# Moving the five z blocks of each head group behind the recurrence steps, in a one-core decoder trunk

## The chip, the cores and the metric

The kernel runs on one core of a Trainium2 chip. The metric is the device time of one execution in microseconds (us). The median of three executions of the kernel before is 2424.11 us (2422.55 to 2426.43).

## The reference, cut to what matters

The program is one inference step of a two-layer trunk: a retention mixer, then a gated DeltaNet mixer, each followed by a mixture-of-experts half. There are 512 prompt tokens and 8 x 4 sample tokens, with D = 1024. Only the DeltaNet mixer is touched:

```python
def _deltanet_mixer(h, s0, buf, w_in, conv_w, a_log, dt_bias, norm_g, w_out):
    p = h @ w_in
    qkv, buf_new = _causal_conv(p[..., :DN_CONV_CH], buf, conv_w)
    qkv = jax.nn.silu(qkv).astype(F32)
    z = p[..., DN_CONV_CH:DN_CONV_CH + DN_VW]
    ...
    o, s = _gated_delta_chunked(q, k, v, g, beta, s0.astype(F32))
    o = _rms_norm(o, norm_g) * jax.nn.silu(z.astype(F32).reshape(B, L, DN_V_HEADS, DN_DV))
    return o.reshape(B, L, DN_VW).astype(h.dtype) @ w_out, s.astype(s0.dtype), buf_new.astype(buf.dtype)
```

`_gated_delta_chunked` goes through the tokens in chunks: in each it builds a lower triangular matrix of the products of the keys, solves with it, and updates a state S that the next chunk reads. The gate z is needed only at the end of a chunk, where the normed output is multiplied by silu(z).

## The kernel before, in words

`delta` does the DeltaNet mixer in four groups of four value heads. A group has 21 *units*, numbered U = 21 g + r. Units r = 0 to 15 project v, q and k: each is 8 matmuls of 128x272 (two units make one block of 128 channels over all 544 tokens). After a block's second unit, ScalarE (ACT) copies it out of the bank, VectorE (DVE) convolves it with four instructions (`convolve`, L1771 and L1773), and ACT takes the silu. Units r = 16 to 20 project z: four of 8 matmuls of 128x512 for the four prompt chunks (L1275), and one of 32 matmuls of 32x128 for the sample tokens (L1269). For each, ACT takes the silu (L1526, L1530) and GpSimd (POOL) multiplies by the norm's gain (L1688, L1691). The float32 matmuls run as two passes, so the trace counts 16 where the program has 8.

The recurrence of a group is a list of 81 to 83 *steps* made by `group(g)`. Those named below are: SA, the first step, which transposes the sample tokens' rows (L1418); A1, AD, A3, A5, which for each chunk of 128 tokens (x = 4 g + i) normalise keys, make decays and multiply keys by keys (L1294, L1310); L0, X and P, the levels of the triangular solve (X is L1367, P is L1377); S1, S2, S3, the sample tokens' state update (L1455, L1465, L1476), with the states coming from and going to memory; C1 to C5, the chunk chain through the state S (L1317 to L1353; C5 transposes the finished output, L1353, and multiplies by z on DVE, L1857). Step AM (only in the last group) is a quarter of a modulation product, 8 matmuls of 32x128 (L184); there are 32 of them for eight 2 MB blocks of weights, which come through the same ring of three weight slots as the projections.

`schedule()` writes out one order of all these items, and each engine, and the DMA queue of SP, walks through that one order and issues its own part of each item. Each engine is strictly in order, so an item placed early holds whatever stands behind it. The order before: 16 units of group 0; then, for each group g, two z units and one matmul of group g, after which the steps of group g stand merged evenly with the other z matmuls of group g and the 16 projection units of group g + 1. In the last group the three z units left are spread over the first quarter of the steps and the 32 AM items over the stretch from 0.30 to 0.98 of them. `merge` places item i of a list of n at (i + 0.5)/n unless it is given places.

Of the kernel before, what the change touches and what calls it, by code (L numbers as in the profile page):

```python
# [23 lines left out]
KD = D // P  # L24
# [994 lines left out]
def delta(core, t, masks):  # L1019
# [9 lines left out]
    G = HEADS  # L1029
    UN = 21  # L1030
# [3 lines left out]
    with Stage(core, "dn") as st:  # L1034
# [10 lines left out]
        u, S = st.sb("u", [P, 4, P]), st.sb("S", [P, 4, P])  # L1045
# [26 lines left out]
        def a_steps(x):  # L1072
            return [(n, x) for n in ("A1", "AD", "A3", "A5")]

        def b_steps(p):
            out = [("L0", p)]
            for l in range(1, 5):
                out += [("X", p, l), ("P", p, l)]
            return out + [("X5", p), ("P5", p), ("X6", p), ("P6", p)]

        def c_steps(g):

            x = NC * g
            out = [("CV", x), ("C2", x), ("C3", x)]
            for i in range(1, NC):
                out += [("CV", x + i), ("C1", x + i), ("C4", x + i - 1), ("C2", x + i), ("C5", x + i - 1), ("C3", x + i)]
            return out + [("C4", x + NC - 1), ("C5", x + NC - 1)]

        def s_state(g, hp):
            return [("S1", g, hp), ("S2", g, hp), ("S3", g, (hp, 0)), ("S3", g, (hp, 1))]  # L1090
# [5 lines left out]
        def conv_steps(g):  # L1096
            return [("CO", g, n) for n in range(len(conv_rows(g)))]
# [4 lines left out]
        def merge(*lists, at={}):  # L1102

            keyed = []
            for n, a in enumerate(lists):
                places = at.get(n, [(i + 0.5) / len(a) for i in range(len(a))])
                keyed += [(place, n, v) for place, v in zip(places, a)]
            return [v for _, _, v in sorted(keyed, key=lambda k: k[0])]

        def group(g):  # L1110

            x = NC * g
            out = [("SA", g)] + merge([("SB", g), ("SX", g), ("SP", g), ("S1", g, 0)], a_steps(x) + a_steps(x + 1), conv_steps(g),
                                      at={0: (0.15, 0.4, 0.65, 0.9), 2: (0.0, 0.35, 0.7)})
            out += merge(b_steps(2 * g), a_steps(x + 2) + a_steps(x + 3), s_state(g, 0)[1:],
                         s_state(g, 1) + [("SO", g), ("SN", g), ("SE", g)],
                         at={2: (0.05, 0.12, 0.2), 3: (0.55, 0.65, 0.72, 0.8, 0.86, 0.92, 0.98)})
            c = c_steps(g)
            return out + merge(b_steps(2 * g + 1), c[:10]) + c[10:]

        HEAD = 2
        LAST = [("AM", n, part) for n in range(16, 24) for part in range(4)]

        def schedule():

            first = [0] + [UN * g + 16 for g in range(G)] + [UN * G]
            for g in range(G + 1):
                mm = [("mm", U, k) for U in range(first[g], first[g + 1]) for k in range(KD)]
                if g == 0:
                    yield from mm  # L1130
                elif g < G:
                    yield from mm[:HEAD * KD]
                    yield from merge(group(g - 1), mm[HEAD * KD:])
                else:
                    yield from mm[:HEAD * KD]
                    rest = mm[HEAD * KD:]
                    yield from merge(group(g - 1), rest, LAST, at={1: [0.25 * (i + 0.5) / len(rest) for i in range(len(rest))],
                                                                   2: [0.3 + 0.68 * (i + 0.5) / len(LAST) for i in range(len(LAST))]})

        def unit(U):  # L1140

# [1886 lines left out]
```

How the kernel before makes its waits and increments, by code:

```python
    def __call__(self, ins):  # L72
        self.mark(ins)
        self.eng.wait_ge(self.sem, self.n)
# [57 lines left out]
    def load(self, sp, last):  # L132
        while self.loaded <= last:
            w = self.loaded
            free = self.blocks[w - RING][0] if w >= RING else None
            if free:
                sp.wait_ge(*free)
            for chunks, cols, src in self.blocks[w][1]:
                sp.dma_start(self.ring[:, w % RING, chunks, cols], src).then_inc(self.landed[w % RING], 16)
            self.loaded += 1
# [1 line left out]
    def bias_in(self, sp, n, to=None):  # L143
        l, col = n // (MODW // W), W * (n % (MODW // W))
        if to is None:
            if n > 4:
                sp.wait_ge(self.ada_out, 16 * (n - 4))
            to = self.res[:]
        src = self.dram["b_ada"][l, col:col + W].rearrange("(j o c) -> j o c", j=4, o=1).broadcast_to([4, NS, P])
        sp.dma_start(to, src).then_inc(self.ada_bias, 16)
# [1 line left out]
    def modulation_out(self, sp, n, src=None):  # L153
        l, col = n // (MODW // W), W * (n % (MODW // W))
        sp.wait_ge(self.ada_kept, n + 1)
        src = self.res[:] if src is None else src
        to = self.dram["mod"][:, l * MODW + col:l * MODW + col + W].rearrange("r (j c) -> j r c", j=4)
        sp.dma_start(to, src).then_inc(self.ada_out, 16)
# [17 lines left out]
    def modulate(self, pe, n, bank, part=None):  # L177
# [1 line left out]
        w = self.ada_w[n]  # L179
        if not part:
            pe.wait_ge(*self.arrival(w))
        for k in range(KD) if part is None else range(2 * part, 2 * part + 2):
```

## Time and profile before

| | |
|---|---|
| median of three executions | 2424.11 us |
| profiled execution, its own time | 2426.43 us |
| its span in the trace | 2424.6 us |
| TensorE (PE) busy, whole span | 1989.9 us, 82% |
| VectorE busy | 806.3 us, 33% |
| ScalarE busy | 398.3 us, 16% |
| GpSimd busy | 355.0 us, 15% |
| granted TensorE clock, whole span | 0.899 |
| `delta`, from its first projection to its last C5 | 1205.4 to 1957.9 us |

How to read it: the span is what the trace covers, and the profiled execution's own time is 1.8 us longer. A clock of 1.00 is full speed; 0.5 is half. Inside `delta` the groups can be told apart in the trace by the SA step: SA stands at 1281.1, 1455.2, 1626.8 and 1800.8 us.

### The profile page before, as it was taken

How to read it: one execution, taken by the hardware profiler on the slowest of the kernel's cores; microseconds unless marked ns; L12 is line 12 of the kernel's file. 1: busy time of each engine (PE TensorE's matmuls, PEld its weight loads, DVE VectorE, ACT ScalarE, POOL GpSimd, SP SyncE). 2: the span in 40 equal slices, each digit the busy share in tenths (PEclk: the TensorE clock that was granted, in tenths of full speed). 3: DMA queues.
4: the chain of work that ended last, by engine and by line, in shares of the span. 5: the costliest groups of instructions: out<-in, count | busy, mean ns of one | idle time of the engine just before them, and what ended most of it. 6: DMA issues, size and time to landing. Idle time of an engine off the chain costs nothing. (4 is left out here: it accounts for less than half of the span.)

```text
span 2424.6 us, 33227 instructions
## 1 busy us (share of the span) xinstructions
PE 1989.9 (82%) x13493; PEld 1103.3 (46%) x13493; DVE 806.3 (33%) x1666; ACT 398.3 (16%) x882; POOL 355.0 (15%) x478
## 2 busy tenths in 40 slices
PE   4999898998779949993599989898996869849980
PEld 3443343343324434442575666665754634424430
DVE  0022222222413330005334645646544413320007
ACT  1100010010000002113123223233231100001110
POOL 0101001001102211003203103112021002301004
PEclk8999999999979959996599989999996889869995
DMA  9523442514161059989522212212224581049974
GB/s 325 198 90 114 177 143 89 200 44 165 48 227 63 35 190 328 348 305 325 173 81 93 77 57 87 81 53 89 77 63 143 180 260 52 37 171 329 342 277 166
DMA packets 221210, 381.84 MB, mean 157 GB/s; under 512 B 17133, under 2 KB 88437, under 8 KB 221046
## 3 DMA queue, kind: packets, MB, share of 16 engines
q1 hardware_dynamic: 213970, 354.20, 42.2%
q0 software_dynamic: 7104, 25.69, 2.9%
q8 instruction: 101, 1.65, 0.3%
q14 instruction: 35, 0.29, 0.0%
HBM read 305.23 MB, written 74.63 MB: 157 GB/s over the span
## 5 line engine op out<-in xcount | busy, mean ns | idle before, releaser
L544 PE MATMUL bank<-ring,hT 128*128 128x512 f32 x768 | 344.2, 599 | 5.5 <-POOL ret_v L688 4.4
L1278 PE MATMUL bank<-hT,ring 128*128 128x272 f32 x1024 | 290.8, 422 | 1.3 <-PEq L879 1.3
L2219 PE MATMUL bank<-ring,exp_xT 128*128 128x512 f32 x512 | 231.3, 605 | 15.7 <-issue 12.0
L544 PEld LDWEIGHTS bank<-ring,hT 128*128 128x128 f32 x768 | 143.8, 191 | 191.4 <-issue 183.9
L1278 PEld LDWEIGHTS bank<-hT,ring 128*128 128x128 f32 x1024 | 190.9, 199 | 49.0 <-issue 14.9
L2797 PE MATMUL bank<-ring,oT 128*128 128x512 f32 x384 | 174.2, 615 | 13.4 <-DMA oT<-oT_spill 12.8
L2219 PEld LDWEIGHTS bank<-ring,exp_xT 128*128 128x128 f32 x512 | 96.2, 193 | 131.3 <-issue 126.2
L2797 PEld LDWEIGHTS bank<-ring,oT 128*128 128x128 f32 x384 | 75.3, 198 | 107.6 <-issue 94.5
L1275 PE MATMUL bank<-ring,hT 128*128 128x512 f32 x256 | 117.8, 606 | 0.0
L2238 PE MATMUL bank<-ring,exp_aT 128*128 128x512 f32 x256 | 115.4, 593 | 1.6 <-ACT exp_aT L2273 1.6
L2308 DVE TENSOR_TENSOR exp_a<-bank,exp_sg 128x256 f32<-128x256 f32 x32 | 13.6, 425 | 273.8 <-ACT exp_sg L2291 273.8
L815 DVE SCALAR_TENSOR_TENSOR ret_Ss<-ret_Ss,ret_sdec,bank 128x512 f32<-128x512 f32 x64 | 45.0, 745 | 152.2 <-PE bank L611 152.2
L611 PE MATMUL bank<-ret_v,ret_kds 128*128 128x512 f32 x128 | 72.1, 691 | 19.3 <-POOL ret_kds L712 17.2
L1773 DVE SCALAR_TENSOR_TENSOR dn_y<-dn_pre,dn_conv,dn_y 128x568 f32<-128x568 f32 x96 | 77.8, 810 | 3.4
L1275 PEld LDWEIGHTS bank<-ring,hT 128*128 128x128 f32 x256 | 48.0, 194 | 50.5 <-issue 49.3
L2238 PEld LDWEIGHTS bank<-ring,exp_aT 128*128 128x128 f32 x256 | 46.3, 190 | 49.0 <-issue 46.9
L603 PE MATMUL bank<-ret_Ss,ret_qds 128*32 128x512 f32 x128 | 38.0, 676 | 35.1 <-DMA ret_Ss<-in_state_ret_dram 32.9
L184 PE MATMUL bank<-ring,cT 128*32 128x128 f32 x1536 | 62.5, 316 | 5.3 <-DMA ring<-in_w_ada_dram 5.3
L746 DVE TENSOR_TENSOR ret_turned<-bank,ret_cos 128x512 f32<-128x512 f32 (+1 forms) x20 | 13.8, 689 | 153.9 <-PE bank L544 153.8
L2265 DVE COPY exp_y<-bank 128x512 f32<-128x512 f32 x32 | 22.1, 692 | 110.5 <-PE bank L2238 110.5
L389 ACT ACTIVATE hT<-bank 128x512 f32<-128x512 f32 (+1 forms) x30 | 14.4, 530 | 270.5 <-PE bank L379 270.5
L1695 POOL COPY dn_conv<-dn_pre 128x3 f32<-128x3 f32 x32 | 6.0, 186 | 348.5 <-DVE dn_y L1773 348.5
(441 smaller groups left out, 2574.7 us busy)
## 6 DMA issues: line engine op xcount, KB each, us to landing
ring<-in_moe_w_gu_dram SPq DMA_DIRECT2D x32, 2048.0 KB, 9.1
ring<-in_w_ada_dram SPq DMA_DIRECT2D x24, 2048.0 KB, 8.9
ring<-in_moe_w_down_dram SPq DMA_DIRECT2D x32, 1024.0 KB, 11.4
ring<-in_ret_w_in_dram SPq DMA_DIRECT2D x8, 2048.0 KB, 13.2
ret_Ss<-in_state_ret_dram SPq DMA_DIRECT2D x32, 512.0 KB, 3.7
out_dram<-ret_Ss SPq DMA_DIRECT2D x32, 512.0 KB, 3.2
expert_outputs<-exp_y SPq DMA_DIRECT2D x32, 512.0 KB, 4.4
ring<-in_dn_w_in_dram SPq DMA_DIRECT2D x8, 2048.0 KB, 8.6
```

The lines of the kernel that those rows point to most:

```text
L184: last = pe.matmul(bank[NS * j:NS * (j + 1), 0:P], self.cT[:, k, :], self.ring[:, w % RING, k, P * j:P * (j + 1)], start=(k == 0), stop=(k ...
L544: last = pe.matmul(ps[u % 2][:, :], core.hT[:, k, tok(t)], core.ring[:, w % RING, k, :], start=(k == 0), stop=(k == KD - 1))
L603: last = pe.matmul(o[NS * j:NS * (j + 1), :], qds[:, a, b, :], Ss[:, n % 2, a, :], start=(b < 2), stop=(b >= DECB - 2), skip_group_check=True)
L611: last = pe.matmul(ps[2 + a][:, :], kds[:, n % 2, a * P:(a + 1) * P], v[:, h % 2, NPT, :], start=True, stop=True)
L815: dve.scalar_tensor_tensor(Ss[:, y % 2, a, :], Ss[:, y % 2, a, :], sdec[:, 1, h:h + 1], ps[2 + a][:, :], ALU.mult, ALU.add).then_inc(s["ss ...
L1275: mm = pe.matmul(ps[U % 2][:, :], core.hT[:, k, tok(c)], core.ring[:, w % RING, k, :], start=(k == 0), stop=(k == KD - 1))
L1278: mm = pe.matmul(ps[U % 2][:, 0:HALF], core.ring[:, w % RING, k, c * P:(c + 1) * P], core.hT[:, k, half * HALF:(half + 1) * HALF], start=( ...
L1773: ins = dve.scalar_tensor_tensor(y[:, 0:n], pre[:, F % 2, k:k + n], t.conv[:, ch, k:k + 1], y[:, 0:n], ALU.mult, ALU.add)
L2219: last = pe.matmul(ps[v][:, :], xT[:, v, k, :], wgu[v][:, k, :], start=(k == 0), stop=(k == KD - 1))
L2238: last = pe.matmul(ps[2 + c][:, :], aT[:, v, k, :], wdn[v][:, k, c * W:(c + 1) * W], start=(k == 0), stop=(k == 1))
L2265: eng.tensor_copy(y[:, v, W:D], ps[3][:, :]).then_inc(s["y_kept_dve"], 1)
L2797: last = pe.matmul(ps[2 * (t % 2) + c][0:rows(t), :], oT[:, k, tok(t)], blocks[2 * (k // KD) + c][:, k % KD, :], start=(k == 0), stop=(k = ...
```

## The change

The table of first units and the places given to `merge` go away. The projection units of a group are now projected in one piece: first 16 units merged evenly with the steps of the group before, then the five z units as a tail behind the last of these steps. Group 0 has all its 21 units ahead of any step. The last group has no projection left beside it, and its 32 AM items are merged evenly over all its steps.

```diff
-        HEAD = 2
         LAST = [("AM", n, part) for n in range(16, 24) for part in range(4)]
 
         def schedule():
 
-            first = [0] + [UN * g + 16 for g in range(G)] + [UN * G]
             for g in range(G + 1):
-                mm = [("mm", U, k) for U in range(first[g], first[g + 1]) for k in range(KD)]
-                if g == 0:
-                    yield from mm
-                elif g < G:
-                    yield from mm[:HEAD * KD]
-                    yield from merge(group(g - 1), mm[HEAD * KD:])
-                else:
-                    yield from mm[:HEAD * KD]
-                    rest = mm[HEAD * KD:]
-                    yield from merge(group(g - 1), rest, LAST, at={1: [0.25 * (i + 0.5) / len(rest) for i in range(len(rest))],
-                                                                   2: [0.3 + 0.68 * (i + 0.5) / len(LAST) for i in range(len(LAST))]})
+                steps = group(g - 1) if g else []
+                if g == G:
+                    steps = merge(steps, LAST)
+                mm = [("mm", UN * g + u, k) for u in range(UN) for k in range(KD)] if g < G else []
+                tail = 5 * KD if steps else len(mm)
+                yield from merge(steps, mm[:len(mm) - tail]) if steps and mm else steps
+                yield from mm[len(mm) - tail:] if mm else []
```

Lines below the change stand six lower in the changed file, so L1275 there is L1269, L1278 is L1272, L1353 is L1347, and so on.

On TensorE, at the border between the first and the second group, this stands in a row before (L1353 is the last C5 of a group, L1275 a z matmul, L1418 to L1425 step SA, L1294 step A1):

```order
L1353 MATMUL bank<-ident,dn_ob 128x128 x4
L1278 MATMUL bank<-hT,ring 128x272
L1275 MATMUL bank<-ring,hT 128x512 x17
L1418 MATMUL bank<-ident,dn_qr 32x128 x4
L1420 MATMUL bank<-ident,dn_qr 32x128 x4
L1423 MATMUL bank<-ident,dn_va 32x128 x4
L1425 MATMUL bank<-dn_qr 32x64 x4
L1275 MATMUL bank<-ring,hT 128x512 x2
L1490 MATMUL bank<-ident,dn_conv 27x128 x4
L1275 MATMUL bank<-ring,hT 128x512 x2
L1294 MATMUL bank<-ident,dn_qr 128x128 x4
L1275 MATMUL bank<-ring,hT 128x512 x7
```

And now:

```order
L1347 MATMUL bank<-ident,dn_ob 128x128 x4
L1272 MATMUL bank<-hT,ring 128x272
L1269 MATMUL bank<-ring,hT 128x512 x32
L1263 MATMUL bank<-ring,hT 32x128 x32
L1272 MATMUL bank<-hT,ring 128x272
L1412 MATMUL bank<-ident,dn_qr 32x128 x4
L1414 MATMUL bank<-ident,dn_qr 32x128 x4
L1417 MATMUL bank<-ident,dn_va 32x128 x4
L1419 MATMUL bank<-dn_qr 32x64 x4
L1272 MATMUL bank<-hT,ring 128x272
L1484 MATMUL bank<-ident,dn_conv 27x128 x4
L1272 MATMUL bank<-hT,ring 128x272 x2
```

All 32 prompt matmuls of z and the sample unit have come to stand ahead of SA, and what stands between the first steps is the next group's small matmuls.

On TensorE in the last group, from steps A5 and A1 of the second chunk to the first level of the solve, before (L1269 is the sample unit of z, L1476 step S3, L1377 step P):

```order
L1455 MATMUL bank<-dn_SS,dn_km 32x128 x32
L1310 MATMUL bank<-dn_qr 128x256 x2
L1465 MATMUL bank<-dn_Rvs,dn_TTs 32x128 x2
L1294 MATMUL bank<-ident,dn_qr 128x128 x4
L1367 MATMUL bank<-dn_TT,dn_A 32x32 x32
L1269 MATMUL bank<-ring,hT 32x128 x32
L1476 MATMUL bank<-dn_ue,dn_kds 128x512 x2
L1377 MATMUL bank<-dn_X,dn_T 32x32 x32
```

And now (L184 is an AM item):

```order
L1449 MATMUL bank<-dn_SS,dn_km 32x128 x32
L1304 MATMUL bank<-dn_qr 128x256 x2
L184 MATMUL bank<-ring,cT 32x128 x8
L1459 MATMUL bank<-dn_Rvs,dn_TTs 32x128 x2
L1288 MATMUL bank<-ident,dn_qr 128x128 x4
L184 MATMUL bank<-ring,cT 32x128 x8
L1361 MATMUL bank<-dn_TT,dn_A 32x32 x32
L1470 MATMUL bank<-dn_ue,dn_kds 128x512 x2
L184 MATMUL bank<-ring,cT 32x128 x8
L1371 MATMUL bank<-dn_X,dn_T 32x32 x32
```

The z matmuls have left the last group, and single AM items have come between its first steps.

## Rows read from the trace of the kernel before

**Rows 1.** Windows: engines' busy us, granted clock, DMA share, four groups of steps.
```profile
core 0: us, PE busy (x) PEld busy (x) DVE busy (x) ACT busy (x) POOL busy (x), PEclk, DMA share, GB/s
1281.00:1438.00 157.00, 139.67 (x1960) 102.38 (x1960) 91.67 (x221) 50.15 (x124) 29.30 (x48) 0.96 0.23 69
1455.00:1610.00 155.00, 141.59 (x1968) 102.86 (x1968) 91.90 (x221) 51.87 (x126) 29.43 (x48) 0.95 0.23 71
1627.00:1786.00 159.00, 143.31 (x1963) 104.09 (x1956) 91.69 (x221) 50.27 (x125) 29.08 (x48) 0.94 0.23 69
1801.00:1832.00 31.00, 26.14 (x308) 15.97 (x302) 13.94 (x37) 15.71 (x32) 15.67 (x21) 0.89 0.10 24
1832.00:1957.00 125.00, 88.02 (x1918) 64.94 (x1915) 59.14 (x164) 20.23 (x48) 10.69 (x13) 0.76 0.56 187
```

**Rows 2.** TensorE's timeline, first group: start, us, instruction, passes, idle before and releaser.
```profile
1205.38 61.22 PE L1278 MATMUL bank<-hT,ring 128*128 128x272 f32 x256 [1.27 <-PEq L879]
1266.44 14.75 PE L1275 MATMUL bank<-ring,hT 128*128 128x512 f32 x34
1281.12 0.42 PE L1418 MATMUL bank<-ident,dn_qr 128*32 128x128 f32 x8
...
1299.63 1.93 PE L1269 MATMUL bank<-ring,hT 128*32 128x128 f32 x64
...
1310.57 1.13 PE L1476 MATMUL bank<-dn_ue,dn_kds 32*128 32x512 f32 x4
...
1331.15 1.95 PE L1455 MATMUL bank<-dn_SS,dn_km 128*32 128x128 f32 x64 [2.02 <-issue]
...
1437.81 0.66 PE L1353 MATMUL bank<-ident,dn_ob 128*128 128x128 f32 x4 [2.92 <-DVE dn_ob L1857]
```

**Rows 3.** TensorE's waits in the first group of steps: us, times, longest.
```profile
PE bank L1353 <- DVE dn_ob L1857: 6.5, 4, 2.9
PE bank L1476 <- DVE dn_ue L1953: 5.8, 3, 3.6
```

**Rows 4.** VectorE's timeline, first group, steps A1 and A5 of two chunks.
```profile
1287.27 0.69 DVE L1788 TENSOR_REDUCE dn_ss<-dn_sq 128x4 f32<-128x512 f32 x1 [4.60 <-ACT dn_sq L1567]
...
1295.67 0.69 DVE L1814 TENSOR_TENSOR dn_att<-bank,dn_E 128x512 f32<-128x512 f32 x1 [2.60 <-PE bank L1310]
...
1298.45 0.69 DVE L1788 TENSOR_REDUCE dn_ss<-dn_sq 128x4 f32<-128x512 f32 x1 [1.50 <-ACT dn_sq L1567]
...
1304.62 0.69 DVE L1814 TENSOR_TENSOR dn_att<-bank,dn_E 128x512 f32<-128x512 f32 x1 [2.36 <-POOL dn_E L1719]
```

**Rows 5.** TensorE's timeline, third group: four passes of a unit behind a wait.
```profile
1691.58 2.18 PE L1278 MATMUL bank<-hT,ring 128*128 128x272 f32 x4
```

**Rows 6.** TensorE's timeline, last group: SA, S3, S1, last C5.
```profile
1800.83 0.43 PE L1418 MATMUL bank<-ident,dn_qr 128*32 128x128 f32 x8
...
1831.69 1.13 PE L1476 MATMUL bank<-dn_ue,dn_kds 32*128 32x512 f32 x4
...
1855.62 3.38 PE L1455 MATMUL bank<-dn_SS,dn_km 128*32 128x128 f32 x64 [6.09 <-DMA dn_SS<-in_state_dn_dram]
...
1956.79 1.11 PE L1353 MATMUL bank<-ident,dn_ob 128*128 128x128 f32 x4 [4.75 <-DVE dn_ob L1857]
```

**Rows 7.** TensorE's wait for the sample states in the last group.
```profile
PE bank L1455 <- DMA dn_SS<-in_state_dn_dram: 6.1, 1, 6.1
```

**Rows 8.** GpSimd's timeline, last group: a z multiply ahead of step A3.
```profile
1819.66 1.28 POOL L1688 TENSOR_TENSOR dn_z<-dn_z,dn_ng 128x512 f32<-128x512 f32 x1 [2.46 <-ACT dn_z L1526]
1820.90 1.04 POOL L1716 TENSOR_TENSOR dn_A<-dn_E,dn_a 128x512 f32<-128x512 f32 x1
```

**Rows 9.** VectorE's timeline, last group: the last of A3's scalars, second chunk.
```profile
1817.63 0.16 DVE L1803 SCALAR_TENSOR_TENSOR dn_bk<-dn_a,dn_eG 128x4 f32<-128x4 f32 x1
```

**Rows 10.** SP's queue: the last weight load of the stage.
```profile
1949.44 0.51 SPq L140 DMA_DIRECT2D ring<-in_dn_w_out_dram  x1
```

**Rows 11.** The page's DMA issues: count, KB each, median us to landing.
```profile
ring<-in_w_ada_dram SPq DMA_DIRECT2D x24, 2048.0 KB, 8.9
```

## The prediction, made before the changed kernel ran

> **What bounds the kernel now.** I read the 40 slices of the page first, to see in which part TensorE is not full, then the windows over `delta`, one for each group of steps, then TensorE's waits inside two of these windows, and last the timelines. The chain that ended last tells nothing here: it ends in the final stage, far behind the change. In the windows the reader is to see that TensorE is nearly full in the first three groups and not in the last [rows 1]: idle in groups 1 to 3 is 157.0 - 139.7 = 17.3, 155.0 - 141.6 = 13.4 and 159.0 - 143.3 = 15.7 us, 46.4 us together; in the last group it is 4.9 + 37.0 = 41.9 us, with the clock at 0.76. No other engine is full: VectorE has 91.7 us of 157. So in groups 1 to 3 time is made of TensorE's work plus short waits in a dependent chain (VectorE's last product before C5, the operand of S3 [rows 3]), and projection matmuls are what TensorE does while that chain runs. In the last group the chain itself sets the time.
>
> **What the change does to TensorE.** It removes and adds no matmul. It moves them, so the sum is one of waits. Prices per item: 34 passes of a z matmul took 14.75 us, 0.434 each, 0.868 for a matmul; the sample unit of z took 1.93; 256 passes of a small unit took 61.22 us, 0.478 for a matmul [rows 2].
>
> *Ahead of group 1.* Before, 17 z matmuls stand there (14.75 us); now 32, the sample unit and one small matmul: 27.8 + 1.93 + 0.48 = 30.2 us. No step is there to run beside them. SA of the first group comes 30.2 - 14.75 = **15.4 us later**. This term is sure to 1 us: the engines behind (one silu and one POOL multiply per z unit of 6.9 us) are much shorter than a unit.
>
> *Groups 1 to 3.* The 15.4 us more of z in each border are 15.4 us less of cover among the steps before it. If all of the steps' time were TensorE's, the stretch of steps would shrink by the same 15.4 us and nothing would be lost; if the chain set it, all 15.4 us would be lost. I split the stretch at the first S3.
>
> From SA to S3, 1281.12 to 1310.57, 29.45 us [rows 2]: before, 15 z matmuls, the sample unit and 11 small matmuls fill it (13.0 + 1.93 + 5.3 = 20.2 us); now 28 small ones (13.4). 6.8 us of cover go. What is late then? The chain on VectorE: from the first A1 reduction at 1287.27 to the second chunk's A5 product at 1304.62 is 17.35 us, in which 2.60 + 1.50 us were waits for TensorE [rows 4] that shorten; 13.25 stay. The first reduction comes at SA + 6.15 before; with three small matmuls ahead of it in place of four z ones (1.4 for 3.5 us) it comes at about SA + 4.1. One convolution now stands between A3 and A5 on VectorE (its unit is no longer behind the z units), 3 us, half of it beside the POOL wait of 2.36 [rows 4]: 1.5. From A5 to S3 it is 1310.57 - 1304.62 = 5.95 us. Sum 4.1 + 13.25 + 1.5 + 5.95 = 24.8, and I take 26, as the new order has more places to wait: of the 6.8 us, 3.5 come back and 3.3 are lost. Bounds: 0 and 6.8.
>
> From S3 to the last C5, 127.2 us [rows 2]: 116 small matmuls before, 98 now, 18 x 0.478 = 8.6 us of cover go. Part of this stretch is set by the chain already: the sample states go out and come back by DMA between S3 and the next S1 (1310.57 to 1331.15, ending in a wait [rows 2]), and S3 and C5 wait 5.8 and 6.5 us for VectorE [rows 3]. There the wait grows by what the filler shrinks. The last group does the same steps, with far less filler and no convolutions, in 1956.79 - 1831.69 = 125.1 us [rows 6], at the low clock; so the floor isn't far below 127.2. I take 5 us back and 3.6 lost. Bounds: 0 and 8.6.
>
> So each group loses 3.3 + 3.6 = 6.9 us, between 0 and 15.4; three groups **20.7 us** (0 to 46).
>
> *The last group.* SA comes with z already done. Before, SA to S3 took 30.9 us [rows 6], with three costs that go: POOL waited for z's silu and multiplied z before A3, so the scalars done at 1817.8 were used only at 1820.90 [rows 8, 9], 3.1 us on the chain; the z matmuls ahead of the first A1, 1 us; the sample unit of z stood between X and S3, 3.3 us at the low clock, where two AM items of 0.65 us now stand near it. 7.4 us, less what slower matmuls take when TensorE has less to do: I take 5.4. Behind S3, 24 AM items stand where 32 did, but the chain sets the time there: 1.5 us. The other way goes the last weight load: its AM item now stands behind the last C3 and C4 and not before them, so the load issued at 1949.44 [rows 10] goes 3 to 4 us later and lies closer to the stores and loads that the next stage waits for: 0.5 us. Together **-6.4 us**. Bounds: -15.8 (all z work comes out of the span) and +2 (it gives nothing and the late load shows).
>
> The AM items are early enough in no case to wait for weights: the first two blocks are loaded before the z tail ends, and an AM block now has an eighth of the steps, some 18 us, against the 8.9 us of a 2 MB load [rows 11].
>
> *The sum.* 15.4 + 20.7 - 6.4 = +29.7 us. Against the profiled execution's own 2426.43 that is 2456.1; the median shown lies 2.3 us below that execution, so 2453.8, **2454 us**.
>
> **A rule weighed.** After waits TensorE runs slow for a time: four passes took 2.18 us at 1691.58 [rows 5] where four at 0.239 are 0.96. The mean clock in groups 1 to 3 is 0.96, 0.95 and 0.94 [rows 1]. The Trainium skill, page Perfetto Trace Analysis, section Matmul Optimizations, says that TensorE scales its power with use, so that matmuls should be run back to back in batches. By that rule the change is good: z now runs in batches of five units. By the rows a batch alone gives nothing, since the slow spells lie behind waits inside the steps, and the change puts more waits there. It is a rival below.
>
> **The rivals.**
>
> *Work is work (no change).* All cover comes back: TensorE is full in the steps, the groups shrink by 15.4 us each, and the last group by the whole z work. 15.4 + 0 - 15.8 = 0: 2424 us. For it: TensorE is busy 139.7 of 157 us [rows 1], so most steps find their operand ready. Against: the 46.4 us of waits, which stand in every group.
>
> *The chain is everything (much slower).* No step comes sooner: 15.4 + 3 x 15.4 + 0 = +61.6, 2486 us. For it: the last group's 125.1 us against 127.2. Against: that group had the low clock, which hides how short the chain is at the full one.
>
> *The last group pays for all (faster).* The place is the last group, and the mechanism the granted clock: 0.76 over 125 us is 30 us given up, and 0.89 over 31 another 3.4 [rows 1]. AM spread evenly and waits made even might lift it, and the 6.1 us wait for the states [rows 7] shrink, as weight loads are less crowded. To decide, the gain must pass the 36.1 us of the two other terms; with half of the 33 us more than my 6.4, and groups 1 to 3 losing only 2 us each, it is 15.4 + 6 - 6.4 - 16.5 - 6.1 = -7.6: 2416 us. The batching rule gives the same sign: the clock of groups 1 to 3 at 1.00 would return 0.04 x 157 + 0.05 x 155 + 0.06 x 159 = 23.6 us. Against both: less filler has gone with a lower clock in every window.
>
> **How the numbers follow.** The forecast (each group loses some, 2437 to 2475) has 0.70; work is work 0.11; the chain is everything (2475 to 2490) 0.11; the last group pays 0.08. The range takes the forecast's own 2437 to 2475 and goes towards the no-change case and a little into the chain case: 2429 to 2479. No change from which a measurement could tell it (0.2%, 4.8 us) is half of the second case and a little of the others: 0.08. Faster is the fourth case, 0.08. Slower is what is left, 0.84.
>
> **What would show it.** SA of the first group at 1296.5, not 1281.1 (first term). In each window from SA to the last C5 idle time of TensorE up from 13 to 17 us to some 20 to 25, most of it at S3 and C5, and the distance from SA to SA up from 172 to 174 us to about 180 (second term). The last group, SA to last C5, near 150 us, not 156, with S3 at SA + 25 (third term). I am wrong if SA to SA stays at 172 to 174 us, or reaches 185; if the clock of groups 1 to 3 falls under 0.90, which would add a cost that I put at almost nothing; or if the last group gets under 130 us.

## The result: 2490 us, slower by 2.6%

| | before | after |
|---|---|---|
| median | 2425.3 us (4 executions) | 2490.5 us (2487.5 to 2493.2, 4 executions) |
| ratio to before | | 1.0264, interval 1.0238 to 1.029 |
| profiled execution, its own time | 2426.4 us | 2488.7 us |
| its span | 2424.6 us | 2486.9 us |

The prediction said 2454 us, in 2429 to 2479. The direction was right and the size was not: +65 us came where +30 were expected, and 2490 lies above the range.

### The profile after

These are windows of the changed kernel's trace: busy us of each engine, then the granted clock, the DMA share and GB/s. Each group of steps (SA to the last C5) is followed by the border behind it; the last line is the last group.

```profile
core 0: us, PE busy (x) PEld busy (x) DVE busy (x) ACT busy (x) POOL busy (x), PEclk, DMA share, GB/s
1297.50:1458.30 160.80, 132.73 (x1862) 97.58 (x1862) 90.58 (x221) 46.37 (x119) 25.37 (x45) 0.89 0.22 68
1458.30:1491.00 32.70, 32.70 (x136) 15.42 (x136) 2.94 (x4) 4.26 (x10) 5.52 (x7) 0.95 0.23 73
1491.00:1647.60 156.60, 131.77 (x1870) 96.91 (x1869) 90.44 (x221) 47.35 (x121) 26.15 (x45) 0.90 0.23 70
1647.60:1680.20 32.60, 32.56 (x139) 15.85 (x139) 2.95 (x4) 4.36 (x10) 5.58 (x7) 0.95 0.24 73
1680.20:1840.60 160.40, 132.42 (x1862) 97.45 (x1861) 90.60 (x221) 46.38 (x119) 25.35 (x45) 0.89 0.22 68
1840.60:1872.60 32.00, 31.97 (x134) 15.20 (x138) 2.94 (x4) 3.98 (x9) 5.11 (x6) 0.95 0.24 79
1872.60:2017.00 144.40, 99.95 (x2137) 73.93 (x2129) 72.72 (x201) 29.65 (x73) 23.19 (x32) 0.77 0.47 158
```

Set against [rows 1]: each border has 32 us of solid TensorE work, as the change intends, but the steps have not shrunk. They were 156.7, 154.5 and 158.4 us long and are 160.8, 156.6 and 160.4. (With nothing changed in them, such a stretch differs by up to some 3 us between profiled executions: the first was 156.7 us in the kernel before and 159.8 in e14 below, which touches only the last group.) In the first group TensorE has some 100 passes fewer (x1862, not x1960), yet its idle time in the three groups rose from 13-17 to 25-28 us and the granted clock fell from 0.94-0.96 to 0.89-0.90.

Where the 62.3 us between the two spans lie, with the start of the first projection (1.6 us later in this execution) set apart:

| stretch | before | after | difference | predicted |
|---|---|---|---|---|
| start of the stage | 1205.4 | 1207.0 | +1.6 | 0 |
| first projection to the first SA | 75.7 | 90.5 | +14.8 | +15.4 |
| SA to SA, groups 1, 2, 3 | 174.0, 171.7, 174.0 | 193.5, 189.1, 192.4 | +55.3 | +20.7 |
| last group | 156.0 | 144.4 | -11.6 | -6.4 with the next |
| behind the last C5 | 467.8 | 469.9 | +2.1 | |

One wait in the middle of the first and the third group (4.67 us in the second) shows both halves of the matter. TensorE's timeline in the first group after (start, us, instruction, passes, idle time before it and its releaser):

```profile
1355.71 2.10 PE L1272 MATMUL bank<-hT,ring 128*128 128x272 f32 x8
1364.30 2.07 PE L1470 MATMUL bank<-dn_ue,dn_kds 32*128 32x512 f32 x4 [6.49 <-DVE dn_ue L1947]
1366.30 1.27 PE L1272 MATMUL bank<-hT,ring 128*128 128x272 f32 x2
1367.51 1.06 PE L1378 MATMUL bank<-dn_TTf,dn_A 32*32 32x32 f32 x32
1368.50 2.18 PE L1272 MATMUL bank<-hT,ring 128*128 128x272 f32 x4
1370.61 2.08 PE L1470 MATMUL bank<-dn_ue,dn_kds 32*128 32x512 f32 x4
1372.62 1.28 PE L1272 MATMUL bank<-hT,ring 128*128 128x272 f32 x2
1373.83 1.06 PE L1387 MATMUL bank<-dn_X,dn_T 32*32 32x32 f32 x32
1374.82 3.02 PE L1272 MATMUL bank<-hT,ring 128*128 128x272 f32 x6
```

This S3 (L1470, of the second pair of heads) waited 3.6 us for VectorE before [rows 3]; now it waits 6.49. And what follows runs at half speed: S3 takes 2.07 us where it takes 1.13 at the full clock [rows 2], and four passes of a unit take 2.18 us behind the wait where eight took 2.10 ahead of it. Windows of 3 us give the clock itself, 0.50 (1.2 GHz) until 1376.5:

```profile
1361.50:1364.50 3.00, 0.20 (x2) 0.20 (x4) 2.68 (x4) 0.63 (x1) 0.72 (x2) 0.50 0.12 43
1364.50:1367.50 3.00, 3.00 (x6) 0.80 (x6) 1.08 (x5) 0.00 (x0) 0.00 (x0) 0.50 0.13 44
1367.50:1370.50 3.00, 3.00 (x37) 2.11 (x36) 2.60 (x8) 2.66 (x5) 0.00 (x0) 0.50 0.00 0
1370.50:1373.50 3.00, 3.00 (x7) 1.00 (x6) 0.76 (x3) 0.00 (x0) 0.00 (x0) 0.50 0.02 5
1373.50:1376.50 3.00, 3.00 (x37) 2.26 (x37) 2.31 (x10) 0.75 (x2) 0.00 (x0) 0.50 0.20 61
1376.50:1379.50 3.00, 3.00 (x20) 1.61 (x19) 0.79 (x3) 0.46 (x2) 2.30 (x2) 0.81 0.95 280
```

TensorE counts as busy in a slow spell, so the loss does not show in the idle time. It is in the busy time: of 139.4 us in the first group, 15.4 were moved out, which leaves 124.0 at the old pace, and 132.7 are there.

### The profile page after: what moved, and what is told of

Same layout as the page of the kernel before. It is cut to its first block and busy times, and to the rows that moved or that the text cites. A ratio compares the mean times of both kernels' runs of the same rounds, so it can differ in the third digit from the quotient of the medians.

```text
span 2486.9 us, 33217 instructions
## 1 busy us (share of the span) xinstructions
PE 2012.6 (81%) x13493; PEld 1110.5 (45%) x13493; DVE 802.2 (32%) x1666; ACT 385.8 (16%) x872; POOL 353.3 (14%) x478
## 5 line engine op out<-in xcount | busy, mean ns | idle before, releaser
L1272 PE MATMUL bank<-hT,ring 128*128 128x272 f32 x1024 | 305.3, 433 | 1.3 <-PEq L879 1.3
L544 PEld LDWEIGHTS bank<-ring,hT 128*128 128x128 f32 x768 | 144.3, 192 | 192.1 <-issue 184.7
L1272 PEld LDWEIGHTS bank<-hT,ring 128*128 128x128 f32 x1024 | 194.3, 205 | 54.9 <-issue 20.7
L1269 PE MATMUL bank<-ring,hT 128*128 128x512 f32 x256 | 114.5, 609 | 0.0
L1269 PEld LDWEIGHTS bank<-ring,hT 128*128 128x128 f32 x256 | 50.3, 196 | 62.3 <-issue 61.9
L603 PE MATMUL bank<-ret_Ss,ret_qds 128*32 128x512 f32 x128 | 38.1, 676 | 33.3 <-DMA ret_Ss<-in_state_ret_dram 31.1
L184 PE MATMUL bank<-ring,cT 128*32 128x128 f32 x1536 | 60.0, 307 | 5.2 <-DMA ring<-in_w_ada_dram 5.2
L1470 PE MATMUL bank<-dn_ue,dn_kds 32*128 32x512 f32 x64 | 30.4, 1043 | 33.9 <-DVE dn_ue L1947 33.9
L611 PEld LDWEIGHTS bank<-ret_v,ret_kds 128*128 128x128 f32 x128 | 25.5, 221 | 70.4 <-issue 54.2
```

The lines of the kernel that those rows point to most:

```text
L184: last = pe.matmul(bank[NS * j:NS * (j + 1), 0:P], self.cT[:, k, :], self.ring[:, w % RING, k, P * j:P * (j + 1)], start=(k == 0), stop=(k ...
L544: last = pe.matmul(ps[u % 2][:, :], core.hT[:, k, tok(t)], core.ring[:, w % RING, k, :], start=(k == 0), stop=(k == KD - 1))
L603: last = pe.matmul(o[NS * j:NS * (j + 1), :], qds[:, a, b, :], Ss[:, n % 2, a, :], start=(b < 2), stop=(b >= DECB - 2), skip_group_check=True)
L611: last = pe.matmul(ps[2 + a][:, :], kds[:, n % 2, a * P:(a + 1) * P], v[:, h % 2, NPT, :], start=True, stop=True)
L1269: mm = pe.matmul(ps[U % 2][:, :], core.hT[:, k, tok(c)], core.ring[:, w % RING, k, :], start=(k == 0), stop=(k == KD - 1))
L1272: mm = pe.matmul(ps[U % 2][:, 0:HALF], core.ring[:, w % RING, k, c * P:(c + 1) * P], core.hT[:, k, half * HALF:(half + 1) * HALF], start=( ...
```

## The experiments

All times are medians, with the ratio to the kernel before on the same chip and its interval. Its median there was 2428.6 us beside e1 to e4, 2427.3 beside e5 to e8, 2426.5 beside e9 to e12 and 2429.4 beside e13 to e16, so differences of a few us between runs of different sets mean nothing. Waits, clocks and lengths of groups are those of one profiled execution each. In diffs, `mm` are projection matmuls, and the text behind a # is not part of the edit.

### How much z stands in the border

The placement before is `HEAD = 2` z units ahead of the steps. Three runs use its code with another number. The first has the changed kernel's order in groups 1 to 3, and leaves the AM items at their old places.

```diff
-        HEAD = 2
+        HEAD = 5        # e1_head5_am_old; 3 in e2_head3; 1 in e3_head1
```

> The kernel before with five z units ahead of each group's steps in place of two: in groups 1 to 3 the order of the change, but the 32 AM items at their old places (0.30 to 0.98 of the last group). The last group of the changed kernel took 144.4 us from SA to the last C5, and 156.0 before. Theory A (it is shorter because z left it): 2490 us as with the change, within 3. Theory B (it is shorter because AM is spread evenly): the gain is lost, 2498 to 2502 us. Both expect SA to SA of 189 to 194 us in groups 1 to 3.

> The kernel before with three z units ahead of each group's steps, not two: one unit of 6.9 us less to stand among the steps. Theory A (the dependent chain and the clock set the length of the steps; z matmuls among them cost nothing): 4 x 6.9 us more in the borders, some 4 us less in the last group, 2448 us, with each stretch from SA to the last C5 within 2 us of before (156.7, 154.5, 158.4). Theory B (the prediction's: about half of the cover comes back): 6.9 + 3 x 3.1 - 3 = +13, 2438 us, stretches 3 to 4 us shorter.

> The kernel before with one z unit ahead of each group's steps, not two. Theory A (matmuls among the steps are free): 6.9 us less in each border, 4 x -6.9 + 4 in the last group, 2402 us. Theory B (half comes back, so half is paid going the other way): -6.9 - 3 x 3.1 + 3 = -13, 2412 us. Rival: TensorE was full among the steps already, or SA then waits for the last block's convolution and silu: no gain in groups 1 to 3, 2418 to 2425 us.

| z units ahead | time | ratio | SA to SA, groups 1 to 3 | idle per group | clock | last group |
|---|---|---|---|---|---|---|
| 1 | 2455.2 | 1.0097 (1.0067 to 1.0127) | 188.0, 182.1, 183.0 | 18 to 21 | 0.89 to 0.93 | 163.4 |
| 2 (before) | 2428.6 | | 174.0, 171.7, 174.0 | 13 to 17 | 0.94 to 0.96 | 156.0 |
| 3 | 2464.9 | 1.0135 (1.009 to 1.018) | 190.0, 178.8, 183.8 | 18 to 24 | 0.89 to 0.93 | 155.0 |
| 5 (e1) | 2494.0 | 1.0256 (1.0211 to 1.0301) | 193.5, 192.1, 192.8 | 23 to 28 | 0.88 to 0.89 | 148.5 |

e1 shows that the loss in groups 1 to 3 needs no change of the AM items. Its last group is 7.5 us shorter than before, and 4.1 longer than the changed kernel's, which would put 7.5 us down to z and 4.1 to the even spread of the AM items. That split is rough: e7 below has e1's last group and took 151.9 us for it. The other two runs show that the cost is no line through the number of matmuls moved. One unit fewer ahead leaves *more* cover among the steps and still costs about 25 us, with the clock down to 0.89 in the first group, where the S3 above waits 6.48 us, as it does in the changed kernel (6.49). No forecast on record for this run, 2402 to 2425 us, had that. So a group's time hangs on where its matmuls stand, and not on their number alone.

### The first group alone

```diff
+                HEAD = 5 if g == 1 else 2
```

> The kernel before with five z units ahead of the first group's steps only; the other groups as before. This is the change's first border and first group alone. The first term of the prediction is 15.4 us in the border. Theory D (places and the slow clock): the first group's steps don't get shorter, 15.4 + 3.9 = 19.3 us from SA to SA and its border together (2425 + 15.4 + 4 = 2444 us; SA of the second group 19.5 us later than before, the others' periods as before). The prediction's rate: 8.5 us of it comes back, 2434 us.

2448.5 us, ratio 1.0091 (1.0066 to 1.0117): about +22. The first SA comes 15.1 us later than before, counted from the first projection, and the first group's steps take 160.9 us, not 156.7, with 27.4 us idle and the clock at 0.89. The other groups stay within 3 us of their old times (157.4 and 157.2, before 154.5 and 158.4; last 153.4, before 156.0). So the loss of one group does not carry over to the next beyond that, and the first term of the sum is confirmed.

### More work in the same places

Two useless matmuls ahead of each projection unit (15.3 us more work per group, 46 in all), in the changed kernel:

```diff
+                    if k == 0 and g:
+                        for _ in range(2):
+                            pe.matmul(ps[U % 2][:, 0:HALF], core.ring[...], core.hT[...], start=True, stop=True)
```

> The changed kernel, in which each of the 16 units of groups 1 to 3 runs its first matmul three times (the first two are overwritten): 32 matmuls of 0.478 us, 15.3 us of work for nothing in each group, as much as the z work that the change took out of the steps. If work among the steps is paid in full: +46, 2536 us. If half of it is (the prediction's rate): about +22, 2512 us. Theory A (chain sets the length): no change, 2490 us. If the slow clock is what the change added, and filler keeps it up: below the changed kernel, 2465 to 2485 us, granted clock of the stretches back from 0.89 to 0.95.

2506.7 us, ratio 1.0318 (1.0272 to 1.0365). 46 us of work cost 16: two thirds was absorbed, by waits (21.8, 18.3, 21.5 us, not 28.1, 24.8, 28.0) and a clock of 0.94 in the middle group. So a third was paid when the work was added, and nothing came back when as much was taken away. Work in the stretch is partly free, but not wherever it stands: with as much work in it as before, the first group's steps take 167.6 us, not 156.7.

### Where the convolution stands

It was a suspicion that the convolution on VectorE, now ahead of the S3 above, makes the 6.49 us. `late` tells behind which matmul of the next unit it comes.

```diff
-                follow(..., convolve)
+                follow(..., convolve, 2)       # e5_after_conv_at2; 0 in e6_after_conv_at0
```

> The changed kernel, with VectorE's convolution of a block at the third matmul of the next unit, not the fourth. In the changed order the fourth matmul stands between P and AD of the last chunk, so that the convolution (3.0 us) lies on VectorE between the solve and the operand of S3, where TensorE waits 6.49 us; one matmul earlier it stands before P, where VectorE waits 2.17 us for TensorE anyway, as it did in the kernel before. Theory C (places, not the amount of cover: the change pushed a convolution onto the chain, and the slow clock that follows the longer wait doubles its price): S3's wait back to 3.5 us in the first and third group, the slow spell behind it shorter, 3 to 8 us less per group in two or three groups: 2470 to 2482 us. Theory A (cover alone): 2490 us, no change.

> The changed kernel, with the convolution at the first matmul of the next unit. VectorE then waits for ScalarE's copies of the unit just finished, about 1.5 us each, eight times in a group. Theory C: as the run with the third matmul where the place is the same relative to P, but with more VectorE waits: 2465 to 2490 us. Theory A: 2490 us or more.

2492.5 (1.0264, 1.0233 to 1.0294) and 2516.4 us (1.0359, 1.0327 to 1.0392). In e5 this S3 waits 4.54 us, not 6.49, and step SE's wait of 2.99 is gone, but the first C5 waits 4.68 where it waited 1.72, and the total is the same. In e6 idle time rises to 28 to 33 us a group. The suspicion fell as a cause: the wait moves along VectorE's chain, it does not go.

### The z units lifted, all else in its old place

```diff
-                    yield from merge(group(g - 1), mm[HEAD * KD:])
+                    yield from merge(group(g - 1), mm[HEAD * KD:], at={1: [(24 + i + 0.5) / 152 for i in range(16 * KD)]})
```

`HEAD` is 5; the 16 small units keep the places that they had before, and only the z matmuls among the first steps are gone.

> The kernel before, with the three z units taken out from among the steps and put ahead of them, and nothing else moved: the 16 units of the next group stand between the same steps as before, and AM at its old places. Theory C (places): behind the first S3 the steps take the time of before, waits at S3 of 3.6 us; the part ahead of it gets 3 to 5 us shorter: SA to SA about 184 us, the kernel 2425 + 15.4 + 3 x 11 - 7 = 2467 us. Theory A (amount of cover, and clock by the amount): SA to SA 189 to 193, 2490 us. The prediction's rate: 2454 us.

2473.6 us, ratio 1.0186 (1.0156 to 1.0216). Against e1's 2494.0 (1.0256), with as many matmuls in the border, 17 to 20 us hang on the placement of the 16 units alone. SA to SA is 190.7, 181.9 and 187.2. The S3 waits 3.63 us as before; a new wait of 4.86 us stands where z was, 7 us behind SA, and a slow spell follows it. The clock of the groups is 0.87, 0.93 and 0.88.

This run also prices the clock by itself. Behind the first S3 of a group TensorE has the same instructions in the same order as before. The stretch from there to the last C5, in the first group, before and in e7:

```profile
1310.57:1437.81 127.24, 110.89 (x1638) 84.24 (x1638) 76.80 (x184) 33.70 (x91) 12.98 (x27) 0.95 0.21 64
1316.94:1449.64 132.70, 118.73 (x1638) 88.11 (x1637) 76.81 (x184) 33.70 (x91) 12.51 (x26) 0.88 0.21 62
```

The same 1638 passes are busy 7.8 us longer at the lower clock, idle time is even 2.4 us less, and the stretch is 5.5 us longer. In the second and third group, where the clocks are 0.94 and 0.90 against 0.94 and 0.92, it is 2.6 and 2.0 us longer, within what unchanged stretches differ by. In e5 and e7 a wait that was removed came back elsewhere.

### Filling one wait

Twelve useless matmuls just ahead of the S3 that waits 6.49 us, in each of groups 1 to 3 of the changed kernel. They add to the bank of unit r = 6, so this kernel's projection of that unit, and the output with it, is another one.

```diff
+                        if k == 5 and g and U % UN == 6:
+                            for _ in range(12):
+                                pe.matmul(ps[U % 2][:, 0:HALF], core.ring[...], core.hT[...], start=False, stop=False)
```

> The changed kernel, in which one matmul of the seventh unit of groups 1 to 3 is run 13 times and not once (this makes that unit's result another one). It stands just ahead of the S3 at which TensorE waits 6.49 us; the 12 more take 5.7 us. If a slow spell follows the idle time: the wait falls to about 1 us, the spell behind S3 (some 15 us at half clock, about 6 us lost) goes or shortens, and the kernel gets faster by 3 x 3 to 3 x 6 us though TensorE does 17 us more: 2472 to 2481 us. If the clock has nothing to do with it: no change, 2490 us. If TensorE's work counts in full: 2507 us.

2483.8 us, ratio 1.023 (1.0199 to 1.0261), 7 us under the changed kernel with 17 us more work (3 x 5.66, the first line below). The interval overlaps that of the changed kernel (1.0238 to 1.029), so the time alone does not prove a gain; it does show that the 17 us were not paid. The same place in its timeline:

```profile
1350.32 5.66 PE L1274 MATMUL bank<-hT,ring 128*128 128x272 f32 x24
1355.82 1.08 PE L1276 MATMUL bank<-hT,ring 128*128 128x272 f32 x4
1357.89 1.13 PE L1474 MATMUL bank<-dn_ue,dn_kds 32*128 32x512 f32 x4 [0.98 <-DVE dn_ue L1951]
1358.94 0.73 PE L1276 MATMUL bank<-hT,ring 128*128 128x272 f32 x2
1359.60 0.69 PE L1382 MATMUL bank<-dn_TTf,dn_A 32*32 32x32 f32 x32
```

S3 (L1474 in this file) is back at 1.13 us and the 32 passes behind it at 0.69, not 1.06. The clock of the groups is 0.92 to 0.93. S3 itself starts 66.0 us behind SA, 66.8 in the changed kernel: what the group gains (158.0 us, not 160.8) comes mostly behind it, where the same passes run at the full clock. The third group gains 3.5 us in the same way and the second nothing.

### Moving real matmuls into the waits

The same with matmuls that are needed: 7 of them pulled ahead of that S3 from the slots behind it, in the kernel before (e10); 7 there and 3 each ahead of another S3 and an S1 (e11); 12 in the changed kernel (e12).

```diff
-                    yield from merge(group(g - 1), mm[HEAD * KD:])
+                    yield from pull(merge(group(g - 1), mm[HEAD * KD:]), [S3])   # S3 is that step, with the count 7
```

> The kernel before, with seven of the next group's matmuls moved up to stand just ahead of the first S3 of the second pair of heads, where TensorE waits 3.6 us, taken one each from seven places behind the first solve. No work is added. Theory D (waits, and the slow spell that follows them, are what costs): the wait goes, and with it the slow spell at 66 to 80 us behind SA in the groups that have one; 2 to 8 us less per group, 2405 to 2420 us. If the chain behind needs the seven elsewhere: waits come up there, 2425 to 2435 us.

> As the run before it, and three more matmuls each moved up ahead of the second S3 of the first pair of heads (wait 1.6 us) and of the second S1 (wait 2.0 us). Theory D: 1 to 4 us less per group than that run, 2400 to 2418 us. If P and X of the second solve, which then have one matmul between them and not two, wait instead: 2420 to 2440 us.

> The changed kernel, with twelve of the next group's matmuls moved up ahead of the S3 at which it waits 6.49 us (the run with useless matmuls there took 2483.8 us). Theory D: as much clock comes back and no work is added, 3 x 4 to 3 x 8 us less than the change: 2466 to 2479 us. If twelve places behind the first solve then lack their matmul and wait: 2485 to 2495 us.

2420.0 (0.9977, 0.9953 to 1.0002: no difference that can be told), 2442.8 (1.0076, 1.0046 to 1.0106: slower than before) and 2505.0 us (1.0314, 1.0279 to 1.0348). In e10 the S3 waits 0.43 us in the first group, not 3.63, but S1 then waits 4.19 (2.02 before). In e12 the first C5 waits 5.14, not 1.72. Cover taken from one place is missing in another.

### Filling all the waits

What was open after these: whether the clock is a cause of size, or e8 a stroke of luck. Four runs put useless matmuls of 128x240 (0.42 us each) ahead of the steps that wait. They write columns of the projection banks that nothing reads, and nothing real changes its place in the order; where such a bank has to be free first, TensorE waits for that ahead of them.

```diff
+                def fill(bank, n, new):
+                    for _ in range(n):
+                        pe.matmul(ps[bank][:, HALF:4 * P], core.hT[:, 0, 0:P], core.hT[:, 1, 0:4 * P - HALF], start=new, stop=new)
...
+                    n = FILL.get((what, x, l), 0)
```

`FILL` names the step and the count: 7 ahead of the long S3 in groups 1 to 3 (e13); 61 in the last group, from 1 to 11 at a step (e14); both, and 16 more in each of groups 1 to 3 (e15); in the changed kernel 46, 40 and 46 in the groups and 68 in the last, 200 in all or 84 us of work (e16; the expectation on record counts them as 38, 40, 38 and 64).

> The kernel before, with 7 useless matmuls of 128x240 (about 0.42 us each at the full clock, 2.95 us) just ahead of the one S3 of the second head pair that waits 3.5 to 3.6 us in each of groups 1 to 3; they write columns that nothing reads. Theory 'the clock follows the waits': the slow spell behind that wait (SA+62 to SA+74 before) goes, the clock of the groups rises from 0.94-0.96 to 0.97 or more, and each group gets some 4 us shorter: 2412 to 2420 us. Rival 'only the waits count': the useless matmuls stand in time that is idle anyway, nothing moves: 2425 to 2429. Rival 'work is work': they cost their own 9 us: 2435.

> The kernel before, with useless matmuls in the eleven waits of the last group only (61 of them, 26 us at the full clock; the waits there sum to some 36 us). Theory 'the clock follows the waits': the clock of the last group, 0.78, rises above 0.90; its TensorE work on the chain gets shorter, and the group falls from 156 us to 135 to 145: 2408 to 2418 us. Rival 'only the waits count': the group stays at 156 or grows by what is overfilled: 2425 to 2430, with the clock up or not. Rival 'work is work': 2430 to 2450.

> The kernel before, with both of the fillings above and more useless matmuls ahead of the other S3, the X5 and the C5 that wait 0.8 to 2.9 us in groups 1 to 3 (16 per group, 6.7 us). Clock theory: groups 1 to 3 at a clock of 0.98 or more and 150 us or less each, the last as in the run that fills it alone: 2395 to 2412 us, below the kernel before. Waits alone: 2425 to 2430. Work is work: 2445 or more.

> The changed kernel with useless matmuls in the waits of all four groups (38 in groups 1 and 3, 40 in group 2, 64 in the last: some 76 us of work at the full clock, in 125 us of waits). Clock theory, by which TensorE's work of a group took 8.7 us longer than the same matmuls at the old pace: the clock of groups 1 to 3 goes from 0.89 to 0.96 or more, and each gets 6 to 9 us shorter; the last group gets shorter too: 2455 to 2470 us. What then stays over the kernel before (30 to 45 us) is the waits themselves, 10 to 12 us a group. Rival, waits alone set the time: 2488 to 2492. Work is work: over 2500.

| | time | ratio to before | SA to SA, groups 1 to 3 | clock of the steps | last group | its clock |
|---|---|---|---|---|---|---|
| e13 | 2428.1 | 1.001 (0.9985 to 1.0034) | 177.9, 175.0, 176.1 | 0.94, 0.94, 0.95 | 156.1 | 0.79 |
| e14 | 2422.6 | 0.9958 (0.9935 to 0.998) | 177.1, 171.7, 173.8 | 0.95, 0.95, 0.94 | 149.2 | 0.93 |
| e15 | 2410.8 | 0.9928 (0.99 to 0.9956) | 173.9, 168.3, 172.0 | 0.97, 0.99, 0.97 | 150.3 | 0.90 |
| e16 | 2452.9 | 1.0102 (1.0075 to 1.0129) | 185.9, 183.1, 182.3 | 0.98, 0.97, 0.99 | 138.9 | 0.91 |

The profiled execution of e13 took 2437.9 us and that of e14 2427.5, 10 and 5 over their medians. Two forecasts of the clock theory missed: e14 was to bring the last group to 135 to 145 us and the kernel to 2408 to 2418, and e15 groups 1 to 3 to 150 us of steps or less, where 158.3, 152.6 and 156.3 stand. In e14 groups 1 to 3, which it does not touch, sum to 522.7 us and not 519.7: that much is chance.

e16, windows of the steps of group 1, the border behind it, the steps of groups 2 and 3, and the last group:

```profile
1295.30:1450.10 154.80, 141.49 (x1954) 109.58 (x1953) 90.41 (x221) 46.40 (x119) 25.95 (x45) 0.98 0.23 70
1450.10:1481.20 31.10, 31.08 (x140) 14.86 (x140) 2.95 (x4) 4.27 (x10) 5.58 (x7) 1.00 0.25 76
1481.20:1633.20 152.00, 140.62 (x1950) 109.46 (x1949) 90.49 (x221) 47.49 (x121) 26.11 (x45) 0.97 0.24 72
1664.30:1816.40 152.10, 139.89 (x1955) 108.90 (x1955) 90.49 (x221) 46.42 (x119) 25.89 (x45) 0.99 0.24 72
1846.60:1985.50 138.90, 118.20 (x2274) 91.19 (x2266) 72.36 (x201) 29.53 (x73) 23.22 (x32) 0.91 0.50 164
```

The place of the 6.49 us wait in e16's timeline, with the useless matmuls of 0.21 us a pass ahead of S3 (L1476 in this file; the row leaves out the first of their 24 passes):

```profile
1355.77 4.82 PE L1256 MATMUL bank<-hT 128*128 128x240 f32 x23
1362.21 1.13 PE L1476 MATMUL bank<-dn_ue,dn_kds 32*128 32x512 f32 x4 [1.62 <-DVE dn_ue L1970]
1363.27 0.73 PE L1278 MATMUL bank<-hT,ring 128*128 128x272 f32 x2
1363.92 0.69 PE L1384 MATMUL bank<-dn_TTf,dn_A 32*32 32x32 f32 x32
```

84 us of useless work made the changed kernel 37.5 us faster (ratio 1.0264 to 1.0102). Group 1 has 92 passes more (x1954, not x1862) and TensorE is busy only 9 us longer there, where its fill is 46 x 0.42 = 19 us: the real matmuls take 10 us less. No real work was moved or removed, and the same passes are shorter, so the clock is a cause and not only a sign. Even the border, in which nothing was changed, goes from 32.7 to 31.1 us.

TensorE's waits in group 1, first of the changed kernel and then of e16 (line waited for: us, times, longest):

```profile
PE bank L1347 <- DVE dn_ob L1851: 7.9, 4, 3.4
PE bank L1470 <- DVE dn_ue L1947: 6.5, 1, 6.5
PE bank L1361 <- DVE dn_TT L1869: 3.7, 1, 3.7
PE bank L1489 <- DVE dn_oq L1970: 3.0, 1, 3.0
PE bank L1371 <- DVE dn_X L1876: 2.2, 1, 2.2
```

```profile
PE bank L1476 <- DVE dn_ue L1970: 5.0, 4, 1.6
PE bank L1455 <- issue: 2.2, 1, 2.2
PE bank L1353 <- DVE dn_ob L1874: 1.4, 3, 0.5
PE bank L1384 <- DVEq L1914: 1.3, 1, 1.3
PE bank L1465 <- DVE dn_Rvs L1960: 1.0, 1, 1.0
```

No wait is over 2.2 us any more in that group.

e13 went against the clock theory's forecast of 2412 to 2420. With this one wait filled (0.79 us left of 3.63) the slow spell did not go: it came a little later and was longer. Windows of its first group, up to the wait, around it and behind it:

```profile
1284.20:1346.20 62.00, 56.56 (x922) 38.25 (x922) 36.09 (x88) 23.78 (x51) 20.75 (x31) 1.00 0.27 83
1346.20:1361.20 15.00, 12.86 (x96) 7.56 (x95) 8.68 (x26) 4.38 (x10) 0.00 (x0) 0.74 0.25 70
1361.20:1444.80 83.60, 76.25 (x959) 60.74 (x957) 46.70 (x108) 21.98 (x63) 8.45 (x17) 0.92 0.18 56
```

In 3 us windows the clock is 0.5 from 69 to 78 us behind SA, where before it was 0.52 from 66 to 69. In its third group the spell at this place is gone, but another stands at 51 to 54, behind a wait of 2.45 us of S1, and the one at 117 is longer than before. So this single wait isn't the whole of the cause. Which idle time brings a spell is open.

e15 is the version that beats both: 0.7% under the kernel before. Its first group still has two slow spells, shorter together than before (windows from SA to the last C5: groups 1 to 3, last group).

```profile
1277.60:1435.90 158.30, 147.91 (x2005) 110.27 (x2005) 91.47 (x221) 50.31 (x124) 29.20 (x48) 0.97 0.23 69
1451.50:1604.10 152.60, 145.87 (x2012) 108.79 (x2012) 91.76 (x221) 52.03 (x126) 29.38 (x48) 0.99 0.25 72
1619.70:1776.00 156.30, 147.88 (x2004) 109.58 (x2003) 91.51 (x221) 50.30 (x124) 29.30 (x48) 0.97 0.23 70
1791.70:1942.00 150.30, 131.05 (x2346) 96.60 (x2345) 72.97 (x201) 36.09 (x79) 27.09 (x34) 0.90 0.48 156
```

## Why the prediction was wrong

*First term, +15.4: right.* The first SA came 14.8 us later (e9: 15.1), and e9 shows it to be lost whole.

*Third term, -6.4: the right sign, too small.* S3 stands 25.3 us behind SA, predicted 25, before 30.9 [rows 6]: that is 5.6 us, and 5.4 were predicted. The miss is behind S3: 125.1 us became 119.1, 6.0 less, where 1.5 were expected. The bound of -15.8 for "all z work" does not come out of the rows either: at their prices it is 15 x 0.868 + 1.93 = 15.0. Nothing else hangs on it.

*Second term, +20.7: the step that failed.* I wrote that of the 15.4 us taken from each stretch of steps 8.5 come back. The steps even grew, by 4.1, 2.1 and 2.0 us, and +55.3 us stand where +20.7 did. e15 and e16 have both placements with their waits filled and nearly the same clock (0.97 to 0.99), so their difference is an estimate of what the placement costs without the clock. It is 551.3 - 514.2 = 37.1 us for SA to SA of three groups. The other 55.3 - 37.1 = 18.2 us are then the clock's: the changed kernel gives 575.0 - 551.3 = 23.7 us back in these groups when filled, the kernel before 519.7 - 514.2 = 5.5. The split is good to a few us, since the fills differ in count and place and each sum carries some 3 us of chance. Per group (of groups 1, 2, 3 in brackets):

| | predicted | waits filled (e15 to e16) | as run (before to after) |
|---|---|---|---|
| time that comes back, SA to S3 | 3.5 | 2.6 (1.5, 4.9, 1.5) | 2.4 (1.2, 4.9, 1.2) |
| time that comes back, S3 to the last C5 | 5 | 0.1 (2.0, -4.3, 2.7) | -5.2 (-5.3, -7.0, -3.2) |
| slow clock | 0 | | 6.1, in the rows above |
| lost per group | 6.9 | 12.4 | 18.4 |

So two terms were wrong. The 5 us behind S3 was a choice within 0 to 8.6, and the measured value lies at the end of no return, or beyond it. I had read the last group's 125.1 us as a floor that "isn't far below 127.2", and then took back 5 all the same. The low clock of that group seemed to leave room below, but e14, at 0.93, makes the whole of it only 6.8 us shorter. That fits a stretch whose length the dependent chain sets, most of it on VectorE by TensorE's waits, so that the work taken out was not what it waited for; no run shortened VectorE's work to prove it. The rival "the chain is everything" was nearest on this part. What neither it nor the forecast had is the place of the matmuls that stay: both count how much cover goes, and e7 is 17 to 20 us faster than e1 with as much gone. How much of these us is clock and how much is waits, and so how much of the 37.1 us is placement rather than amount, stays open. A small reading was off too: the 1.50 us in [rows 4] counted as a wait for TensorE is a wait for ScalarE there.

The other one is the clock, put "at almost nothing". I had seen that slow spells lie behind waits and that the change puts more waits there, and gave the consequence no price. Filling gives the changed kernel 7.6, 6.0 and 10.1 us a group back (e16), and the kernel before 5.5 in all three (e15). The sign that the prediction named for this, a clock of groups 1 to 3 under 0.90, came in two of them (0.89, 0.90, 0.89); SA to SA passed the 185 named as well.

*The rivals.* "The chain is everything" gave 2486, near to 2490, by errors that cancel: it counts 46.2 us for groups 1 to 3 where 37.1 are left without the clock, has no clock cost (18.2 us), and counts nothing for the last group (-11.6). "Work is work" fell with the steps, which did not shrink, and with e16. "The last group pays" had the clock right as a lever and its size wrong: 0.76 over 125 us was read as 30 us given up, and e14, with that group at 0.93, shows 6.8. In a group that the chain sets, a slow TensorE cost little.

*The rule weighed.* Five z units in one batch brought nothing of themselves, as the prediction had said: the border runs at 0.95, slow only in its first 6 us, behind the last C5's wait of 3.4 us (in e16, where that wait is filled, 1.00), and the steps between the batches run at 0.89. The batching rule of the Trainium skill (Perfetto Trace Analysis, Matmul Optimizations) favours this change; here the kernel got slower by it. The Trainium skill's page TensorE: Matmul & The Clock Gate, Part 1, What's actually happening, says it the other way round: the slow clock is the default, and activity releases it. By that rule idle time within the steps is what to look at, and e16 agrees: 200 useless matmuls in the waits, 37.5 us faster.

## What to carry to other kernels

Where an in-order engine fills the waits of a chain with independent work, taking work from there need not shorten the stretch (here nothing came back behind S3); ask of each stretch whether the engine or the chain sets it, and give nothing back in the second case. Where the remaining work stands can matter as much as how much of it there is (e7 against e1). A wait has a second price, the slow clock behind it, which hides in the engine's busy time: compare the duration of one and the same instruction on both sides of the wait. If no real work fits the waits, useless matmuls that write where nothing reads are worth a try (0.7% on the kernel before; filling its one longest wait alone brought nothing), and real ones pulled from elsewhere only moved the wait in e10 to e12.

## What the runs showed of the hardware

- S3's four passes of 32x512 take 1.13 us at the full clock and 2.07 at 0.50, 32 passes of 32x32 0.69 and 1.06. The first take 1.83 times as long, the small ones 1.54 times.
- A mean clock overstated what it cost here. In the changed kernel's first group (1 - 0.89) x 160.8 = 17.7 us were given up by the clock, and filling the waits brought it to 0.98 and 7.6 us back from SA to SA. In the last group before, 156.0 us at 0.78 are 34 us given up, and 0.93 brought 6.8. These are gains with the useless matmuls in, so the clock's own price can be somewhat higher.
- A small change of order moves the clock by much: 0.96 with two z units ahead, 0.89 with one and 0.90 with three, in the first group.
